# An eleventh place in the weight ring of a hybrid DeltaNet, Conformer and MoE layer, with the MoE sum kept in PSUM

**Trace summary.** How to read it: one execution, slowest core, us unless ns; L and a number is a source line. 1 busy time by engine, 2 the same in 40 slices (tenths; PEclk the granted TensorE clock), 3 DMA queues, 4 the chain that set the end, 5 groups by cost and what they waited for, 6 DMA issues and landing times.

```text
span 1258.8 us, 14248 instructions
## 1 busy us (share of the span) xinstructions
PE 1215.8 (97%) x5880; PEld 574.1 (46%) x5880; DVE 469.9 (37%) x998; ACT 161.6 (13%) x302; POOL 7.6 (1%) x27
## 2 busy tenths in 40 slices
PE   8999999999999999999999999999999999999996
PEld 6887888875533333333333333333333333333332
DVE  2584797252523332223332222432223432222223
ACT  2231200310101100011110001101001100100002
POOL 2000000000000000000000000000000000000000
PEclk8989998999989999999999999999999999999999
DMA  6323111199589999999999999999999999999993
GB/s 187 134 70 132 68 68 67 68 365 427 220 369 430 425 429 424 430 426 428 428 427 427 427 427 428 428 428 427 427 426 429 427 429 425 429 427 429 427 427 151
DMA packets 45058, 436.39 MB, mean 347 GB/s; under 512 B 6025, under 2 KB 6250, under 8 KB 20378
## 3 DMA queue, kind: packets, MB, share of 16 engines
q1 hardware_dynamic: 44850, 435.31, 82.9%
q10 hardware_dynamic: 136, 0.10, 0.1%
HBM read 434.35 MB, written 1.05 MB: 346 GB/s over the span
## 4 chain that ended last, share of the span: by engine, by line
PE 78%; DMA 17%; DVE 3%; ACT 1%; issue 1%; DVEq 0%; SPq 0%; ACTq 0%
PE psum L719 73%; DMA ring<-in_w_gate_up 16%; PE psum L1054 2%; PE psum L1025 1%; PE psum L1031 1%; DVE ring L1402 1%; DMA acc<-in_x 0%; PE psum L740 0%; DVE ring L1331 0%; DVE ring L1263 0%; ACT ring L518 0%; DVE acc L1669 0%; DVE ring L1259 0%; PE psum L775 0%; DVE work L1541 0%
## 5 line engine op out<-in xcount | busy, mean ns | idle before, releaser
L719 PE MATMUL psum<-ring,work 128*64 128x512 f32 (+2 forms) x3256 | 735.3, 595 | 20.6 <-DMA ring<-in_w_gate_up 18.6
L719 PEld LDWEIGHTS psum<-ring,work 128*64 128x64 f32 (+2 forms) x3256 | 242.4, 139 | 484.3 <-issue 442.8
L1533 DVE COPY work<-psum 128x512 f32<-128x512 f32 x33 | 22.8, 692 | 520.9 <-PE psum L719 520.9
L719 PE MATMUL psum<-ring 128*128 128x256 f32 (+5 forms) x920 | 199.1, 373 | 3.3 <-DVE ring L1395 2.7
L719 PE MATMUL psum<-work 64*128 64x512 f32 (+4 forms) x984 | 191.2, 458 | 4.3 <-DVE work L1359 2.9
L719 PEld LDWEIGHTS psum<-ring 128*128 128x128 f32 (+1 forms) x920 | 165.2, 194 | 31.4 <-DVE ring L1395 3.5
L719 PEld LDWEIGHTS psum<-work 64*128 64x128 f32 (+3 forms) x984 | 84.1, 168 | 68.5 <-issue 60.3
L1560 DVE TENSOR_TENSOR acc<-acc,psum 128x1024 f32<-128x1024 f32 x66 | 77.4, 1213 | 4.8 <-PE psum L719 4.8
L665 ACT ACTIVATE work<-psum 128x512 f32<-128x512 f32 x33 | 19.7, 598 | 402.7 <-PE psum L719 402.7
L685 ACT ACTIVATE work<-psum 128x512 f32<-128x512 f32 x33 | 19.7, 598 | 244.3 <-PE psum L719 244.3
L1541 DVE TENSOR_TENSOR work<-psum,tabE 128x512 f32<-128x512 f32 x62 | 39.9, 686 | 29.3 <-PE psum L1054 29.3
(11 more groups left out here) (222 smaller groups left out, 410.6 us busy)
## 6 DMA issues: line engine op xcount, KB each, us to landing
ring<-in_w_gate_up SPq DMA_DIRECT2D x128, 2048.0 KB, 30.3
ring<-in_w_down SPq DMA_DIRECT2D x64, 2048.0 KB, 29.7
ring<-in_w_in SPq DMA_DIRECT2D x6, 2048.0 KB, 8.9
ring<-in_w_merge SPq DMA_DIRECT2D x4, 2048.0 KB, 7.8
ring<-in_w_out SPq DMA_DIRECT2D x2, 2048.0 KB, 13.8
ring<-in_w_conv_out SPq DMA_DIRECT2D x1, 2048.0 KB, 7.7
ring<-in_w_dn_out SPq DMA_DIRECT2D x1, 2048.0 KB, 8.3
acc<-in_x SPq DMA_DIRECT2D x1, 1024.0 KB, 5.5
```

The lines of the kernel that those rows point to most:

```text
L719: return nc.tensor.matmul(o, l, r, start=a, stop=z, **kw)
L1533: V.tensor_copy(gu_s[:, 512:1024].rearrange("p (four c) -> p four c", c=P), pb[1].rearrange("p (c four) -> p four c", c=P)).then_inc(S["ev ...
```

**Old kernel.**

| what | value |
| --- | --- |
| median of 3 runs | 1256.21 us (1253.96 to 1259.38) |
| the profiled execution | 1260.58 us, its span 1258.80 us |
| mean granted TensorE clock | 0.986 |
| TensorE busy | 1215.8 us (97%) |
| DVE, ACT busy | 469.9 us (37%), 161.6 us (13%) |
| HBM read | 434.35 MB |

**Computes.**

```python
h = h + mixer_block(rms_norm(h, norm_mix_g), ...)
hn = rms_norm(h, norm_ffn_g)
logits = hn @ w_router + b_router                  # top 4 of 32, softmax over those
gu = xb @ w_gate_up[e] + b_gate_up[e]              # 1024 -> 2 x 1024, per expert
act = (clip(up, -7, 7) + 1) * min(gate, 7) * sigmoid(1.702 * min(gate, 7))
y = act @ w_down[e] + b_down[e]                    # 1024 -> 1024
h = h + sum over the 4 chosen experts of gate weight * y
out = rms_norm(h, final_norm_g)
```

**Patch.** The MoE sum stays in PSUM, in banks 6 and 7 for token half 0 and 2 and 3 for half 1, over all blocks: the bias matmuls open the banks (eight of 32 rows and 256 columns, in four row groups, the gates for them turned by eight matmuls instead of two transposes), each scatter adds to them, and four matmuls with the identity add the residual rows during blocks 20 to 23. `turn_gu` writes to banks 0 and 1 instead of 2 and 3. `normed` and `hN` are gone: the gather reads `acc`, and the one-hot carries the row's root. `work` is gone: 4096 of its columns are place 10 of the ring, and what the experts need lies in 3712 columns behind it, partly in one another's room. The order of loads is the same, with (1,4) issued right behind (0,4) without a wait, and the waits of `next_load` reach eleven chunks back. The gain rows are loaded after the last chunk, into a place of the ring. The last block has a function of its own (`closing_block`) on each engine: the scatters of the block before run ahead of its last gate_up quarter, the last quarter and the last half of down come in two loads each, bias to product runs in two halves, down's first half starts with the first of these, and nothing is prepared for a next block. The final scaling reads PSUM, and the output leaves in four stores.

```diff
-PLACES = 10
+PLACES = 11
+RESIDUAL = 20
...
-        ring = sb("ring", [P, 2 * KT * GU + FT * D])
+        WORK = 2 * KT * GU + FT * D
+        KEPT = WORK + 4 * D
+        ring = sb("ring", [P, KEPT + 3712])
-        place = [ring[:, at * CHUNK:(at + 1) * CHUNK] for at in (0, 1, 2, 3, 8, 9, 4, 5, 6, 7)]
+        place = [ring[:, at * CHUNK:(at + 1) * CHUNK] for at in (0, 1, 2, 3, 8, 9, 4, 5, 6, 7, 10)]
...
+        def total_at(t):
+            return psum[:, 6:8, :] if t == 0 else psum[:, 2:4, :]
...
-            sp.dma_start(bd[0:E, :], b_down[0]).then_inc(s_bd, 16)
+            for i in range(4):
+                sp.dma_start(bd[i * E:(i + 1) * E, :], b_down[0][:, i * 256:(i + 1) * 256]).then_inc(s_bd, 16)
...
             load(0, 4, 0)
+            load(1, 4, 1)
-                used, its_part = divmod(chunk(p, part) - PLACES, PARTS)
+            def released(i):
+                used, its_part = divmod(i - PLACES, PARTS)
...
+            def next_load(p, part, e):
+                released(chunk(p, part))
+                if p == E - 1 and part in (3, 5):
+                    load_fine(p, part, e, s_fine[part // 4])
+                else:
+                    load(p, part, e)
-            next_load(1, 4, 1)
             next_load(1, 5, 1)
...
-                if p == 4:
-                    sp.wait_ge(s_bm, 4)
-                    sp.wait_ge(s_ovv, 1)
-                    for c, dst in ((0, spare), (1, early[:, 0:512])):
-                        src = final_norm_g[c * 512:(c + 1) * 512].rearrange("(a d) -> a d", a=1)
-                        sp.dma_start(dst, src.to_broadcast([P, 512])).then_inc(s_gf, 16)
+            def load_gains(n):
+                i = PARTS * (position(n) + 1)
+                released(i)
+                for c in range(2):
+                    src = final_norm_g[c * 512:(c + 1) * 512].rearrange("(a d) -> a d", a=1)
+                    sp.dma_start(gain_row(n, c), src.to_broadcast([P, 512])).then_inc(s_gf, 16)
...
+                    mm(total_at(t)[:, c, :], pT[r, n % 2, t * P:(t + 1) * P], y_s[r, :], False, last_of_all)
...
+                        mm(total_at(t)[:, i // 2, cols_], gT[r, t * P:(t + 1) * P], bd[r, :], i % 2 == 0, False).then_inc(s_bm, 1)
+            def residual(t, c):
+                mm(total_at(t)[:, c, :], ident[:, :], acc[:, t, c * 512:(c + 1) * 512], False, False)
...
+            def closing_block(n):
+                S, p = MAIN, position(n)
+                pe.wait_ge(m_ye, n)
+                if n >= NB:
+                    turn_pt(S, n)
+                    gather(S, n)
+                    turn_gathered(S, n)
+                wait(pe, S, "xg", n)
+                for q in range(KT // 2):
+                    if q == KT // 2 - 1:
+                        scatter(S, n - 1, 0)
+                        scatter(S, n - 1, 1)
+                    landed(pe, p, q)
...
+                turn_gu(S, n)
...
+                for f in range(FT):
+                    if f % 4 == 0:
+                        pe.wait_ge(m_hh, closing(n) + f // 4 + 1)
+                        landed(pe, p, 4 + f // 4)
+                    if f == 6 and p == E - 1:
+                        pe.wait_ge(s_fine[1], 16)
...
             for t in range(NT):
-                last = nc.tensor.transpose(pb[2][0:E, t * P:(t + 1) * P], gat[:, t, :], ident[:, :])
+                for i in range(4):
+                    last = mm(pb[2][i * E:(i + 1) * E, t * P:(t + 1) * P], gat[:, t, :], ident[:, :])
...
-            for n in range(NB):
+            for n in range(NB - 1):
                 expert(n)
-            tail(pe, further(pe), NB, expert, last_scatter)
+            closing_block(NB - 1)
+            tail(pe, further(pe), NB, closing_block, last_scatter)
...
-                if n > 0:
-                    add(MAIN, n - 1, 0)
-                    add(MAIN, n - 1, 1)
-                    v.wait_ge(m_add, 2 * n)
                 xg_copy(MAIN, n + 1, xg)
-                if n == 0:
-                    add_output_biases()
```

More of the change, by code:

```diff
@@ L975, in turn_router @@
                 pe.wait_ge(s_wov, NT * (ks[-1] // 4) + t + 1)
-                rows_ = acc[:, t, :].rearrange("p (q c two) -> p q two c", two=2, c=P)
+                rows_ = natural(acc[:, t, :])
                 for k in ks:
@@ L1575, in expert, with closing_block @@
                 swiglu(MAIN, n)
-                if n > 0:
-                    add(MAIN, n - 1, 0)
-                    add(MAIN, n - 1, 1)
-                    v.wait_ge(m_add, 2 * n)
                 xg_copy(MAIN, n + 1, xg)
-                if n == 0:
-                    add_output_biases()
-            def last_adds(n):
-                for t in range(NT):
-                    add(MAIN, n, t)
-                v.wait_ge(m_add, 2 * (n + 1))
+            def closing_block(n):
+                S = MAIN
+                if n >= NB:
+                    onehots(S, n)
+                    xg_copy(S, n, xg)
+                gu_copy(S, n)
+                bias = table(n)[:, 0:2 * FT].rearrange("p (f g) -> p f g", g=2)
+                for b in range(2):
+                    f = slice(b * FT // 2, (b + 1) * FT // 2)
+                    now = closing(n) + b + 1
+                    wait(v, S, "t", n, b + 1)
+                    V.tensor_tensor(tS[:, f, :, :], pb[b].rearrange("p (f g s) -> p f g s", f=FT // 2, g=2),
+                                    bias[:, f, :].unsqueeze(3).to_broadcast([P, FT // 2, 2, SLOTS]), ALU.add).then_inc(S["tb"][0], 1)
+                    wait(v, S, "tb", n, b + 1)
+                    V.tensor_scalar(tS[:, f, 0, :], tS[:, f, 0, :], 7.0, None, ALU.min).then_inc(m_hd, 1)
+                    V.tensor_scalar(tS[:, f, 1, :], tS[:, f, 1, :], 7.0, -7.0, ALU.min, ALU.max).then_inc(m_hd, 1)
+                    wait(v, S, "t", n, 2)
+                    v.wait_ge(m_hd, 3 * now - 1)
+                    V.scalar_tensor_tensor(out=hid[:, f, :], in0=tS[:, f, 1, :], scalar=1.0, in1=tS[:, f, 0, :],
+                                           op0=ALU.add, op1=ALU.mult).then_inc(m_hd, 1)
+                    v.wait_ge(m_hd, 3 * now)
+                    v.wait_ge(m_hs, now)
+                    V.tensor_tensor(hid[:, f, :], hid[:, f, :], sg[:, f, :], ALU.mult).then_inc(m_hh, 1)
@@ new lines, in scaled_rows @@
+            def scaled_rows(n):
+                v.wait_ge(s_gf, 32)
+                for t in range(NT):
+                    v.wait_ge(s_r3, NT + t + 1)
+                    V.reciprocal(st[:, 22 + t:23 + t], st[:, 22 + t:23 + t]).then_inc(s_r2, 1)
+                    v.wait_ge(s_r2, NT + t + 1)
+                    for c in range(2):
+                        V.scalar_tensor_tensor(out=acc[:, t, c * 512:(c + 1) * 512], in0=total_at(t)[:, c, :], scalar=st[:, 22 + t:23 + t],
+                                               in1=gain_row(n, c), op0=ALU.mult, op1=ALU.mult).then_inc(s_f4, 1)
@@ L1657, in _ @@
             v.wait_ge(s_ord, 3)
[L1658 removed]
+            for n in range(NB - 1):
                 expert(n)
[L1660 to L1670 removed]
+            closing_block(NB - 1)
+            tail(v, further(v), NB, closing_block, scaled_rows)
 _INS = ['x', 'meta_tokens', 'norm_mix_g', 'w_in', 'conv_qkv_w', 'a_log', 'dt_bias', 'dn_norm_g', 'w_dn_out',
```

221 lines of the change are left out of this document (120 added, 101 removed).

**Estimate beforehand.** It took the end to be set by when the weight stream runs plus what follows its last chunks. -4.9 - 1.7 - 0.7 - 3.4 = -10.7 us on the median 1256.21 gave 1245.5 us, range 1240.5 to 1251.

**After the run.** Faster: a run takes 0.99% less time than it did.

The changed kernel takes 1243.81 us (median of 5 runs, 1243.03 to 1247.88); the kernel before took 1254.60 beside it (5 runs, 1253.96 to 1259.38). The ratio is 0.9901, 95% interval 0.9878 to 0.9923, so the change is faster, by 1.0%. The forecast was 1245.5, range 1240.5 to 1251.

The account below looks back on a forecast made before the run.

Parts of the forecast that it names:

- eleventh place: Weight ring: chunk (1,4) no longer waits for block 0 and the stream runs one chunk further ahead; -4.9 us.
- gain rows last: Weight stream: the two gain loads queue behind the last chunk instead of between chunks; -1.7 us, 1.2 by bytes.
- start of the blocks: Block 0 to block 1: later start, shorter bias stage, clock falling again; release 0.7 us earlier, -0.7 (-2.7 to +3).
- the end: After the last gate_up chunk lands: half-wise last block, earlier down, smaller last store; -3.4 us (-4.9 to 0).
- DVE adds, other edits in the blocks: Inside the blocks: removed adds and other edits run beside TensorE or are hidden by its lead; 0 us.
- What bounds it: Whole block phase: the end is set by when the weight stream runs, plus what follows its last chunks.
- What the release is worth: Second idle of the stream, before block 1's first part frees a place: an earlier release gains at most 2.7 us.
- A: Rival at the blocks' start: later start, bias waits and longer low clock make the release 3 us late; -7.0, chance 0.16.
- B: Rival in the last block: the clock falls and down runs at 1.2 GHz, 2.5 us lost; -8.2, chance 0.14.
- C: Rival: ACT is not held by its branch and the second idle closes; -14.2 us, 1242.0, chance 0.10.
- D: Rival in the blocks: scatters adding to open banks lengthen TensorE's block; slower from +0.75 us a block, 1295, chance 0.04.
- E: Rival at the ring: place 10 is not free in time, (1,4) waits as before; -5.8 us, 1250.4, chance 0.02.

Follow-up runs that it names:

- e1: The changed kernel with ten places in the ring instead of eleven; 1249.54 us, ratio 0.9912 to the kernel before.
- e2: The changed kernel with two further loads of the gain rows, to DRAM, behind the fifth expert's weights; nothing reads them; 1246.23 us, ratio 0.9901.
- e5: The changed kernel with six more matmuls of 128 rows between the bias stage and block 1, result unused; 1250.57 us, ratio 0.9933.
- e8: The changed kernel with four DVE adds of 128x512 per block put back, on columns that nothing reads; 1245.22 us, ratio 0.9883.
- e6: The changed kernel with six more matmuls of 32 rows between the bias stage and block 1, result unused; 1252.71 us, ratio 0.9959.
- e3: The changed kernel with ACT's copy of the last block's output moved behind its branch on further blocks; 1245.53 us, ratio 0.9891.
- e0: The changed kernel once more, nothing edited; 1246.56 us, ratio 0.9893 to the kernel before.
- e4: The changed kernel with block 31's two scatters moved behind the last gate_up quarter and its transposes; 1245.09 us, ratio 0.9884.
- e9: The changed kernel with ACT's last copy behind its branch, block 31's scatters behind the transposes, and TensorE's count read before the last block; 1244.87 us, ratio 0.9880.

**Why the prediction was right, and where it was not.**

| term | forecast | measured | from |
| --- | --- | --- | --- |
| eleventh place | -4.9 | -5.7 | e1 |
| gain rows last | -1.7 | -1.1 to -1.7 | e2; the landings before |
| start of the blocks | -0.7 | -4.4 to -5.0 | A to T less the two above; e5 loses 4.5 by a delay of 5.4 |
| the end | -3.4 | -4.0 | the two traces |
| DVE adds, other edits in the blocks | 0 | 0 | e8, and 26.88 us a block |
| mixer | 0 | +3.1 in the profiled execution | A in the two traces |

**What bounds it: right.** The blocks kept their 26.88 us, the stream its 427 GB/s, and every microsecond by which the stream came earlier came off the end.

**The place: right.** (1,4) was issued behind (0,4) without a wait, and the first idle, counted by landings, is 7.0 us (332.01 to 343.90 less one chunk of 4.9) where it was 13.0 (324.13 to 342.01, less the same). The 0.8 us by which e1 is above 4.9 is within what two traces differ by.

**The gain rows: right in the mechanism,** between the price by bytes, which the forecast had put in brackets, and the 1.7 that it took.

**The start of the blocks: the step that failed.** The forecast let the release after the bias stage come 0.7 us earlier and gave the term a range of -2.7 to +3; between the two traces the release came 6.04 us earlier (364.92 - 319.43 = 45.49, before 51.52). By the rows above, against the earlier trace rows:
- block 0 starts 13.17 us after A instead of 12.59: +0.6, where I took +1.2;
- block 0's gate_up takes 13.95 us instead of 15.65: -1.7, which I had not looked at, though the window has a clock of 0.86 there;
- the bias stage takes 2.3 us instead of 4.6: -2.3, where I took -1.9;
- the first part of block 1 ends 3.83 us after the bias stage instead of 6.42: -2.6, where I took 0. The forecast expected the clock to fall again and priced it at 1.7 if it didn't; it did not fall.

So in this pair of traces 4.3 of the 6.0 us are TensorE's clock (1.7 and 2.6). For block 0 the forecast had not looked at the clock at all, and for block 1 it put the fall, one value of two, into the sum. What made the clock fall in the kernel before stays open. No run put the old waits or the old shapes back by themselves, e6 shows only that matmuls of 32 rows can do it here, and block 0 lost its clock ahead of any bias matmul.

Nor is it shown that the old falls come in every execution of that kernel, and its runs speak against it. The mean granted clock is on record for 44 of them, and in 9 it is 0.990 or more. An estimate from that: 0.990 leaves an execution of 1255 us at most 26 us at the lower level (2 x 0.0105 x 1255); the two falls would take 10.2 of them (329.1 to 332.5 and 359.8 to 366.6), and 16 would be left for the mixer and the end, where all twelve traces have more than 18. So the 4.3 us hold for the execution that was traced, and a part of that for the kernels.

**What the release is worth: too low.** I bounded it by the second idle's 2.7 us, from one window. By landings that idle was 3.5 us (from 367.47 to 375.83 before, less a chunk), and e5 puts back 5.4 us of delay and loses 4.5.

**The end: right in its steps, with a size off by 0.6 us.** Down at T + 7.13 (forecast 7.45), the copy at T + 14.33 (14.65), the square 3.40 behind it (3.49), the span's end at T + 24.89 (25.5). That ACT is held by its branch and that the adds therefore give nothing was a choice between two readings; e3 shows that it holds. Half of the 0.6 us lies ahead of the copy, the rest in small parts behind it.

The Trainium skill, "Runtime: NRT & Kernel Launch", section "Instruction fetch mechanics", says that a taken branch to code outside the prefetched stretch stalls until that code is fetched. Both engines' traces agree: ACT's square waited 1.6 us behind its branch until e3 covered it, and TensorE's branch lasted 3.3 to 3.8 us in every trace shown. The DMA view has packets of the kind "instruction" in both stretches of the changed kernel: two in TensorE's branch (1232.0 to 1235.3) and one between ACT's branch and the square (1236.4 to 1239.0). It does not say for which engine they are. ACT's own branch record shows 50 ns all the same; the hold is only in the gap that follows it.

**The rivals.** A is refuted: the release was 6 us early, not 3 late. B did not happen in the changed kernel's trace, but its mechanism did in two of the ten others, at 1.7 us. C came half true: the second idle closed, but ACT was held. D is refuted by 26.88 us a block, E by the issue of (1,4) at 319.8.

**The total.** The forecast of -10.7 is near the measured difference of medians, -10.8, and part of that nearness is luck. The steps from A on gave 15.8 us between the two traces, and the mixer took 3.1 of it back; the runs of e0, the same kernel, give a difference of 14.1. Over all runs, 49 of the kernel before and 9 of the changed one, the means differ by 12.7 (1258.5 and 1245.8). Three runs of each had the same mean clock, 0.992; they differ by 10.6 (1254.3 and 1243.7).

**What to carry to other kernels.**

When a stream has to wait for its consumer's start, cost the clock of that start too, and read it in more than one execution: here the work removed gave 1.7 us (0.6 lost, 2.3 won), and between the two traces the clock that no longer fell gave 4.3. A microsecond at the release after the bias stage was worth most of a microsecond at the end (e5, e6), so a stage ahead of such a release deserves a look at its clock. And at the end of a kernel with branches, place each engine's branch where the engine has something to wait for anyway: moving one copy, two scatters and one load of a count took 3.0 us off the end, and once ACT's branch and the scatters were out of the way, TensorE's branch was what was late.

**What was not expected of the hardware.**

**The mixer's time differs between executions by up to 7 us.** A lies between 313.67 and 320.71 us in eleven traces of kernels with the same mixer. The granted clock falls at other places in some of them than in others. Two stretches of the changed kernel's trace, which has A at 319.43:

```profile
152.00:172.00 20.00, 19.03 (x152) 16.91 (x151) 17.63 (x51) 0.95 (x2) 0.00 (x0) 0.91 0.20 68
260.00:272.00 12.00, 9.61 (x37) 7.78 (x36) 10.87 (x12) 0.69 (x1) 0.00 (x0) 0.86 1.01 402
```

and the same two in the trace of e2, which has A at 313.67:

```profile
152.00:172.00 20.00, 19.03 (x159) 17.42 (x159) 18.28 (x52) 0.95 (x2) 0.00 (x0) 1.00 0.31 106
260.00:272.00 12.00, 11.71 (x54) 9.99 (x54) 7.96 (x12) 0.00 (x0) 0.00 (x0) 1.00 0.98 381
```

A goes with the clock. The mean granted clock up to A is 0.98 in e2 (A at 313.67), 0.96 in the changed kernel's first trace (319.43) and 0.95 in e9 (320.71). The kernel before and e4 share a clock and, within 0.3 us, a time, although their mixers lie in different buffers. The window up to A, before and then in e4:

```profile
0.00:316.31 316.31, 303.99 (x1621) 250.04 (x1621) 180.88 (x440) 63.10 (x118) 7.62 (x27) 0.97 0.43 159
```

```profile
0.00:316.58 316.58, 304.09 (x1621) 250.06 (x1621) 180.19 (x439) 63.05 (x118) 7.58 (x27) 0.97 0.43 159
```

So the 3.1 us that the mixer took in the first pair of traces are the clock's, and no cost of the moved buffers, the rival that e0 left open. Much of the spread of the medians between these runs, some 4 us, is of that size. What makes the clock fall at one place in one execution and at another in the next was not tried.

**TensorE can be busy nearly without a break and still lose its clock:** in e6 it was busy for 4.95 of 5 us and then 3.91 of 4 us, from 358.57 on with matmuls of 32 rows, and the clock went from 1.00 to 0.88 and then 0.50; with 128 rows in their place, in e5, it stayed at 1.00. That is one trace of each.
